# Building the S5 transition matrices of all blocks in the input projection and keeping them in DRAM

**Trace summary.** The page is one execution under the profiler, slowest core; times in us unless marked ns, Lnnn a source line. Parts: engine busy times, 40 slices in busy tenths (PEclk is TensorE's granted clock), DMA queues, the critical chain, the costliest instruction groups (busy, mean ns, idle before and its releaser), DMA issues.

```text
span 2981.3 us, 30933 instructions; the slowest of 8 cores (2910.0 to 2981.3 us)
## 1 busy us (share of the span) xinstructions
PE 2165.3 (73%) x11267; PEld 1082.8 (36%) x11424; DVE 943.3 (32%) x1261; ACT 673.6 (23%) x1264; POOL 298.3 (10%) x346
## 2 busy tenths in 40 slices
...
DMA packets 373108, 182.35 MB, mean 61 GB/s; under 512 B 332000, under 2 KB 362848, under 8 KB 366176
## 3 DMA queue, kind: packets, MB, share of 16 engines
...
## 4 chain that ended last, share of the span: by engine, by line
PE 52%; DMA 23%; DVE 14%; issue 6%; ACT 5%; DVEq 0%; SPq 0%; ACTq 0%; POOLq 0%
PE ps L1071 15%; PE ps L1084 11%; DMA WB<-w_ffn_in 9%; PE ps L889 6%; DMA wmg<-w_in 4%; PE ps L926 4%; PE ps L352 4%; PE ps L788 4%; DMA wcv<-w_in 3%; PE ps L721 2%; PE ps L709 2%; DVE T L423 2%; DVE SI L423 2%; DMA wmg<-w_s_up 2%; PE ps L336 2%
## 5 line engine op out<-in xcount | busy, mean ns | idle before, releaser
L1071 PE MATMUL ps<-hT,WB 128*128 128x512 bf16 x2759 | 656.0, 399 | 69.4 <-DMA WB<-w_ffn_in 65.8
L1071 PEld LDWEIGHTS ps<-hT,WB 128*128 128x128 bf16 x2816 | 282.8, 101 | 441.8 <-issue 199.8
L1084 PE MATMUL ps<-WB,agr 128*128 128x512 bf16 x1380 | 328.5, 401 | 18.3 <-DMA WB<-w_ffn_out 11.6
L1076 DVE TENSOR_TENSOR agr<-ps,sgt 128x512 bf16<-128x512 f32 x88 | 60.9, 692 | 740.3 <-PE ps L1071 740.3
L1074 ACT ACTIVATE sgt<-ps 128x512 f32<-128x512 f32 x88 | 52.6, 597 | 805.9 <-PE ps L1071 805.8
L709 PE MATMUL ps<-U_b,Mst 128*128 128x128 bf16 x128 | 36.6, 286 | 267.8 <-DVE Gim L423 155.5
L889 PE MATMUL ps<-hT,wmg 128*128 128x512 bf16 x1001 | 224.9, 378 | 1.2
L1084 PEld LDWEIGHTS ps<-WB,agr 128*128 128x128 bf16 x1408 | 143.3, 102 | 203.5 <-issue 94.2
L788 PE MATMUL ps<-hT,wcv 128*128 128x512 bf16 x752 | 171.8, 389 | 45.9 <-DMA wcv<-w_in 45.1
L106 POOL DMA_DIRECT2D WB<-w_ffn_in x88 | 100.5, 1143 | 773.2 <-DMA WB<-w_ffn_in 340.3
L625 POOL TENSOR_TENSOR Mst<-Mst,cF 128x128 bf16<-128x128 bf16 x128 | 71.8, 597 | 822.9 <-ACT Mst L623 822.9
...
## 6 DMA issues: line engine op xcount, KB each, us to landing
...
```

What stands on the lines that cost most here:

```text
L1071: S.op("pe", lambda e, pb=pb, s=s, k=k, cs=cs, wb=wb: e.matmul(pb[:, 0:512], lhsT=wb[:, s, k, :], rhs=hT[:, k, cs], start=(k == 0), stop=( ...
L1084: S.op("pe", lambda e: e.matmul(pb[:, 0:512], lhsT=agr[:, k, 128 * t:128 * t + 128], rhs=wb[:, k, :], start=(k == 0), stop=(k == 10)), rea ...
```

**Old kernel.**

| | before |
|---|---|
| median of 2 runs | 3015.25 us (2941.73 and 3088.78) |
| profiled execution | 2982.38 us, span 2981.3 us |
| TensorE busy in the span | 2165.3 us (73%) |
| VectorE / ScalarE / GpSimd busy | 943.3 / 673.6 / 298.3 us |
| input stage, 20 to 297 us: PE, DVE, ACT busy | 191.6 / 52.4 / 160.4 us |
| tables to end of the 8 blocks (297 to 963 us) | 666 us |
| the rest (963 to 2981 us) | 2018 us |

**Task.**

```python
h = rms_norm(h_stream, g_mix_pre)              # 2064 x 2048 per batch
u_s, x_c, b_c, c_c, gl_s, gl_c = split(h @ w_in)
# s5_bidirectional(u_s): 64 groups of 16 channels, 64 complex states, 2 directions
ar, ai = exp(lr*dt)*cos(li*dt), exp(lr*dt)*sin(li*dt)
zr, zi = ((ar-1)*lr + ai*li)/den, (ai*lr - (ar-1)*li)/den
xr, xi = z * (b @ u)                           # complex, per group
s = associative_scan(s[t] = a*s[t-1] + x[t])   # reversed for direction 1
y = d_skip*u + sum over directions of (c_re @ s_r - c_im @ s_i)
y_s = (gelu(y) * sigmoid(gelu(y) @ w_glu + b_glu)) @ w_s_up
merged = sigmoid(gl_s)*y_s + sigmoid(gl_c)*conv_branch(x_c, b_c, c_c)
h_stream += rms_norm(merged @ w_o, g_mix_post)
h_stream += rms_norm((silu(gate)*up) @ w_ffn_out, g_ffn_post)   # SwiGLU FFN
```

**Patch.** The tables are now computed first, ahead of the first tile, in buffers laid over `u_fm`. Factors (`pre_P1`, one direction a step) and products (`pre_P2`, one block a step) form 24 steps that are put between the tiles and projections of the input stage. They use one set of buffers, laid over `gT`. Each block's matrices (1.5 MB) are stored to a DRAM tensor by two SyncE transfers and loaded by one, a block ahead, in the recurrence. `hTt` has one buffer instead of two. `norm_tile` and `usproj` are moved behind the tables unchanged, and `pre_P1` is `stage_P1` for one direction.

```diff
+    scr = nc.dram_tensor("scr", [8, 128, 6144], BF16, kind="ExternalOutput").ap()
...
-        hTts = [A.alloc("hTt%d" % i, [128, 16, 512], BF16) for i in range(2)]
+        _hTt = A.alloc("hTt0", [128, 16, 512], BF16)
+        hTts = [_hTt, _hTt]
...
+        PM = A.overlay("PM", [128, 6144], BF16, "gT", 0)
+        Wb = A.overlay("Wb", [128, 2, 8, 128], BF16, "gT", 12288)
+        pMst = PM[:, 0:4096].rearrange("p (s c) -> p s c", s=16)
+        pM1re = PM[:, 4096:5120].rearrange("p (n c) -> p n c", n=8)
+        pM1im = PM[:, 5120:6144].rearrange("p (n c) -> p n c", n=8)
+        pWre, pWim = Wb[:, 0, :, :], Wb[:, 1, :, :]
+        Dm0 = A.alloc("Dm0", [128, 8, 3, 64], BF16)
...
+        def pre_P1(b, d):
+            n0 = d * 32 + b * 4
...
+            E_ = "dve"
+            tt(E_, tA, cr, a_re, ALU.mult, RD + ["tmpA"], ["tmpA"])
+            tt(E_, tB, ci, a_im, ALU.mult, RD + ["tmpB"], ["tmpB"])
+            tt(E_, r4(pM1re), tA, tB, ALU.subtract, ["tmpA", "tmpB"], [("PM", "m1re", d)])
+            tt(E_, tA, cr, a_im, ALU.mult, RD + ["tmpA"], ["tmpA"])
+            tt(E_, tB, ci, a_re, ALU.mult, RD + ["tmpB"], ["tmpB"])
+            tt(E_, tA, tA, tB, ALU.add, ["tmpA", "tmpB"], ["tmpA"])
+            S.op(E_, lambda e: e.tensor_scalar(out=r4(pM1im), in0=tA, scalar1=-1.0, scalar2=None, op0=ALU.mult),
+                 reads=["tmpA"], writes=[("PM", "m1im", d)])
+            tt(E_, tA, br, w_r, ALU.mult, RD + ["tmpA"], ["tmpA"])
+            tt(E_, tB, bi, w_i, ALU.mult, RD + ["tmpB"], ["tmpB"])
+            tt(E_, r4(pWre), tA, tB, ALU.subtract, ["tmpA", "tmpB"], [("Wb", "re", d)])
+            tt(E_, tA, bi, w_r, ALU.mult, RD + ["tmpA"], ["tmpA"])
+            tt(E_, tB, br, w_i, ALU.mult, RD + ["tmpB"], ["tmpB"])
+            tt(E_, r4(pWim), tA, tB, ALU.add, ["tmpA", "tmpB"], [("Wb", "im", d)])
+
+        def pre_P2(b):
+            KM1 = [("PM", "m1re", 0), ("PM", "m1re", 1), ("PM", "m1im", 0), ("PM", "m1im", 1)]
+            S.dma("sp", scr[b, :, 4096:6144], PM[:, 4096:6144], "scrw1", reads=KM1, writes=[("scr", b, "m1")])
+            for nl in range(8):
+                d, gq = nl // 4, nl % 4
+                n = d * 32 + b * 4 + gq
+                for (j3, col) in ((0, s_c8), (1, s_s8), (2, s_ns8)):
+                    S.op("act", lambda e: e.activation(
+                        out=Dm0[:, nl, j3, :], in_=I2, func=AF.Copy, scale=sm[:, col, n:n + 1]),
+                        reads=[K, "cF"], writes=[("Dm0", nl)])
+            for nl in range(8):
+                d = nl // 4
+                for hh in range(2):
+                    r0, r1 = 64 * hh, 64 * hh + 64
+                    pb, pk = bank()
+                    wre, wim = pWre[r0:r1, nl, :], pWim[r0:r1, nl, :]
+                    mm = [
+                        (pb[:, 0:128], wre, pM1re[r0:r1, nl, :], True, False),
+                        (pb[:, 0:128], wim, pM1im[r0:r1, nl, :], False, True),
+                        (pb[:, 128:192], wre, Dm0[r0:r1, nl, 0, :], True, False),
+                        (pb[:, 128:192], wim, Dm0[r0:r1, nl, 2, :], False, True),
+                        (pb[:, 192:256], wre, Dm0[r0:r1, nl, 1, :], True, False),
+                        (pb[:, 192:256], wim, Dm0[r0:r1, nl, 0, :], False, True),
+                    ]
+                    for (o, l, r, st, sp) in mm:
+                        S.op("pe", lambda e: e.matmul(o, lhsT=l, rhs=r, start=st, stop=sp),
+                             reads=[("Wb", "re", d), ("Wb", "im", d), ("PM", "m1re", d), ("PM", "m1im", d), ("Dm0", nl)],
+                             writes=[pk])
+                    msk = maskA if d == 0 else maskB
+                    slot = 2 * nl + hh
+                    S.op("act", lambda e: e.copy(out=pMst[:, slot, :], in_=pb[:, 0:256]),
+                         reads=[pk], writes=[("PM", "mst", slot)])
+                    S.op("pool", lambda e: e.tensor_tensor(
+                        out=pMst[:, slot, 0:128], in0=pMst[:, slot, 0:128], in1=msk, op=ALU.mult),
+                        reads=[("PM", "mst", slot), "cF"], writes=[("PM", "mst", slot)])
+            S.dma("sp", scr[b, :, 0:4096], PM[:, 0:4096], "scrwM",
+                  reads=[("PM", "mst", sl) for sl in range(16)], writes=[("scr", b, "mst")])
+
+        pre_steps = []
+        for b_ in range(8):
+            pre_steps.append(lambda b_=b_: pre_P1(b_, 0))
+            pre_steps.append(lambda b_=b_: pre_P1(b_, 1))
+            pre_steps.append(lambda b_=b_: pre_P2(b_))
+
+        def pre_step():
+            if pre_steps:
+                pre_steps.pop(0)()
+
...
+        for t in range(8):
+            norm_tile(128 + 128 * t, hT, 128 * t, V_GPRE, dst_key=("hT", t // 4))
+            pre_step()
+        for blk in range(2):
+            srcv = hT[:, :, 512 * blk:512 * blk + 512]
+            usproj(srcv, ("hT", blk), 512, 128 + 512 * blk)
+            pre_step()
+            pre_step()
+        for blk in range(2):
+            hTt = hTts[blk]
+            hk = ("hTt0",)
+            for t in range(4):
+                norm_tile(1152 + 512 * blk + 128 * t, hTt, 128 * t, V_GPRE, dst_key=hk)
+                pre_step()
+            if blk == 0:
+                S.op("dve", lambda e: e.tensor_copy(out=hT[:, :, 1025:1026], in_=hTt[:, :, 0:1]),
+                     reads=[hk], writes=[("hT", 2)])
+            usproj(hTt, hk, 512, 1152 + 512 * blk)
+            pre_step()
+            pre_step()
...
+        while pre_steps:
+            pre_step()
+        S.inherit["gT"] = S.all_events({"PM", "Wb"})
+        checkpoint("A")
+        A.release(m2)
+        MMs = [A.alloc("MM%d" % i, [128, 6144], BF16) for i in range(2)]
+        Mst = [MMs[i][:, 0:4096].rearrange("p (s c) -> p s c", s=16) for i in range(2)]
+        M1re = [MMs[i][:, 4096:5120].rearrange("p (n c) -> p n c", n=8) for i in range(2)]
+        M1im = [MMs[i][:, 5120:6144].rearrange("p (n c) -> p n c", n=8) for i in range(2)]
+
+        def load_MM(b, bf):
+            S.dma("sp", MMs[bf][:], scr[b, :, :], "MM%d" % bf,
+                  reads=[("scr", b, "m1"), ("scr", b, "mst")], writes=[("MM%d" % bf,)])
+
...
-        stage_P1(0, 0)
+        load_MM(0, 0)
         stage_P2a(0, 0)
-        stage_P2b(0, 0)
         for b in range(8):
             nb_ = (b + 1) % 2
+            if b < 7:
+                load_MM(b + 1, nb_)
             stage_D(b, b % 2, 0)
             if b < 7:
                 stage_P2a(b + 1, nb_)
             stage_D(b, b % 2, 1)
-            if b < 7:
-                stage_P1(b + 1, nb_)
             pbs = stage_Y(b, b % 2)
             stage_E(b, pbs)
-            if b < 7:
-                stage_P2b(b + 1, nb_)
```

More of the change, by code:

```diff
@@ L246, in _program @@
     out_d, hs_scr, dbg, debug = env["out_d"], env["hs_scr"], env["dbg"], env["debug"]
+    scr = env["scr"]
     pend = [False]
@@ L297, in _program @@
         gT = A.alloc("gT", [128, 8, NTOK], BF16)
+        sm = A.alloc("sm", [128, 24, 64], F32)
         m1 = A.mark()
@@ L308, in _program, with tsl @@
                   "wus", writes=[("wus", kq)])
+        pA = A.alloc("pA", [128, 4288], F32)
+        S.dma("sp", pA[:], pA_d, "pA", writes=["pA"])
+        LRE, LIM, LDT, BR, BI, CR, CI = 0, 64, 128, 192, 1216, 2240, 3264
+        tbK = A.alloc("tbK", [128, 2, 17 * 64], F32)
+        wtab = A.alloc("wtab", [128, 2, 8 * 64], F32)
+        tbT = A.overlay("tbT", [128, 6, 17 * 64], F32, "u_fm", 0)
+        T_ARG, T_E, T_S, T_C, T_T1, T_T2, T_ARE, T_AIM = range(8)
+        def tsl(i):
+            return tbT[:, i, :] if i < 6 else tbK[:, i - 6, :]
@@ new lines, in TK, with tbv, tt @@
+        def TK(i):
+            return ("tbT", i) if i < 6 else ("tbK", i - 6)
+        def tbv(i, m0=0, m1=17):
+            return tsl(i)[:, m0 * 64:m1 * 64]
+        (s_lr, s_li, s_dt, s_ldt, s_th, s_zr, s_zi, s_den, s_t1, s_t2, s_t3, s_rho, s_phi,
+         s_c8, s_s8, s_ns8) = range(16)
+        def tt(eng, out, a, b, op, reads, writes):
+            S.op(eng, lambda e: e.tensor_tensor(out=out, in0=a, in1=b, op=op), reads=reads, writes=writes)
+        I32 = mybir.dt.int32
+        halfpi = small[:, 33:34]
@@ new lines, in _program, with range_reduce @@
+        S.op("dve", lambda e: e.memset(halfpi, math.pi / 2), writes=[("small", 98)])
+        def range_reduce(r, x, qi, qf, xk, rk, qik, qfk):
+            S.op("dve", lambda e: e.tensor_scalar(out=qi, in0=x, scalar1=1.0 / TWO_PI, scalar2=None, op0=ALU.mult),
+                 reads=[xk, qik], writes=[qik])
+            S.op("dve", lambda e: e.tensor_copy(out=qf, in_=qi), reads=[qik, qfk], writes=[qfk])
+            S.op("dve", lambda e: e.scalar_tensor_tensor(out=r, in0=qf, scalar=-TWO_PI, in1=x, op0=ALU.mult, op1=ALU.add),
+                 reads=[qfk, xk, rk], writes=[rk])
+            S.op("dve", lambda e: e.tensor_scalar(out=qf, in0=r, scalar1=math.pi, scalar2=None, op0=ALU.is_gt),
+                 reads=[rk, qfk], writes=[qfk])
```

(168 more changed lines are left out.)

69 lines of the change are left out of this document (4 added, 65 removed).

**Effect.** The edit cost 7.7% of the run time.

| | before | after |
|---|---|---|
| median | 2966.83 us (10 runs) | 3192.53 us (11 runs) |
| ratio | 1 | 1.0766, 95% interval 1.0722 to 1.081 |
| profiled execution | 2982.38 us | 3174.03 us, span 3173.0 us |
| first operation of the recurrence, median of the 8 cores | 358.5 us | 580.5 us |
| from there to the last block's output, median | 606.4 us | 603.4 us |

The kernel became 7.7% slower. Between the medians lie 226 us. The recurrence begins 222 us later, so the loss lies ahead of it; the two parts behind it are 3 and 4 us shorter. A disturbed execution now and then, a die at a lower clock, is left out of the ratios.

A forecast was written before the change was run, and what follows sets the result against it. VectorE was taken to pace the S5 blocks, and a serial chain to expose moved work in the input stage. Terms -62 -4 +30 +85 +150 -18 = +180 us on about 2960 gave 3140 us, range 3040 to 3240.

The forecast's parts named there:

- Removing the preparation from the blocks: S5 blocks: preparation already hidden beside VectorE's recurrence and TensorE's output; at most 0.5 us a block, about 4 us in all.
- 62 us come off in front of the first block, and some 30 us come back at the start: Before the first block: exposed pA load, tables and first factors go, -62 us; tables before the first tile return +30 us.
- Factor steps in front of a tile: Input stage: VectorE's 9.5 us per factor step delays the next reciprocal; about nine of sixteen fall between tiles, +85 us.
- Product steps: Input stage: eight steps, 13 us of ScalarE plus an exposed 5.84 us load, about 20 us each; +150 us, one better hidden.
- Load waits of the first tiles vanish: Input stage: waits for the first tiles' loads, about 18 us, disappear.
- The rival, that the gaps absorb the moved work and the kernel ends faster: Input stage: engine gaps (TensorE idle about 85 us) absorb nearly all moved work; about 2900 us; faster given 0.04.

**Why the prediction was right, and where its sum was off.**

The forecast was 3140 us (3040 to 3240), slower than before; measured were 3192.53 us (median) against 2966.83. The main cause: the preparation of a block's matrices cost nothing where it stood, and it cost about 250 us where it was put. With the preparation of blocks 1 to 7 taken out of the kernel before altogether, the time did not move (ratio 1.0024, 0.9986 to 1.0061). In the input stage the same work stands in a chain that has no slack at that place: the stage grew by 250 us, and the recurrence begins 222 us later (358.5 to 580.5 us, median of the cores). The prediction had this mechanism. Its steps, one by one:

- Removing the preparation from the blocks gives about 4 us. Right. The recurrence went from 606.4 to 603.4 us. VectorE needed 19 us for the factors, and TensorE needs 18 us for the block's output at the same time; VectorE now waits 17.74 us for it.
- 62 us come off in front of the first block, and some 30 us come back at the start, where the tables now stand. Right. Nothing stands between the last projection and the recurrence now, and the first square starts at 51.5 and not at 18.4 us, +33. With only the tables moved, in the kernel before, the recurrence began 16 us earlier.
- Factor steps in front of a tile hold up VectorE's reciprocal, nine of them, +85 us. Right in mechanism, a little small. ScalarE's wait for the reciprocal grew by 96.0 us. Leaving out the factor steps of seven blocks brought the recurrence forward by 58.6 us, 8.4 us for each of the seven that stood directly in front of a tile; the other seven ran under a projection's matmuls, and no reciprocal waited for them. The Trainium skill (TensorE: Matmul & The Clock Gate, section "Architectural detail: the array is 16× 32×32, not 1× 128×128", its paragraph on engine queue depths) says that VectorE and ScalarE are strict FIFO (first in, first out). By that rule a ready operation waits behind those issued before it; the trace agrees, a reciprocal of 0.16 us with its input ready at 75.70 ran at 87.20.
- Product steps cost ScalarE 13 us each and expose the load behind them, about 20 us each, 150 us in all. This is the term that was mis-sized: 183 us by the trace, 23 us a step. ScalarE's 13.5 us a step were right (107 to 109 us for eight). The load behind a step was taken at 5.84 us, the time of one load in the kernel before; ScalarE stood for 9.7 to 13.4 us, because it must first wait some 2 us for the end of the masks, and the load, issued behind the store, then lands after 6.8 to 10.4 us. That is 75.7 us for seven waits. Leaving the product compute of seven blocks out gave 149 us.
- Load waits of the first tiles vanish, -18 us. Too small: all 30.6 us of load waits in the input stage before are gone. With only the tables moved, 9 us of them went; the rest is covered by the factor steps, as 11.3 us of load waits came back when those were left out. So this term and the factor steps belong together, and together they were right: 96 - 31 = 65 us against 85 - 18 = 67.
- The sum forecast +180 us; with the measured terms it is -62 -3 +33 +96 +183 -31 = +216 us, against 226 us between the medians. Without the 3 us of the blocks it is 219 us, against 222 us at the start of the recurrence. Of the 36 us between the two sums 33 are the product steps.
- The rival, that the gaps absorb the moved work and the kernel ends faster, did not happen. TensorE was idle for about 85 us in the stage, VectorE for over 220, but most of the gaps that the moved work met were the waits of one serial chain (load, square, reciprocal, scale, transpose, multiply), and work put into that chain lengthens it.

The DRAM traffic itself is not the cause. With the stores and reloads kept and only the product compute of seven blocks left out, two thirds of the loss was gone.

One part of the loss hangs on a single word. With the store of the products issued by GpSimd instead of SyncE, the same bytes and the same compute took 3113.4 us: SyncE no longer waits for the masks in front of the next tile's load, which went out at 84.36 instead of 105.67 us, the wait of ScalarE for tile loads fell from 75.7 us to 0.0 and the recurrence began 74.2 us earlier. The Trainium skill (DMA: Bandwidth & Descriptors, section "Issuing engines are not separate DMA queues") says that starting transfers from several engines saves only the time to issue them, which is usually small. Issuing one took 0.34 us here. But an issuing engine also stands at the semaphores of each transfer, with all its later transfers behind it, and taking that out was worth 74 us; the measurement decides. Whether the transfers themselves run as the section says, no run here shows.

What stays open: the last 10 us between the sum of the terms and the medians, though the sum lies within the interval of the ratio (1.0722 to 1.081, that is 214 to 240 us). The part behind the recurrence varies by up to 84 us from core to core in the kernel before (1932 to 2017 us), so the slowest core's time carries some of it.
